# The low part of the weight tiles that ScalarE rounds, made by VectorE in place of GpSimd, in a hybrid recurrent decoder step

**Profile.** The page is one execution under the profiler, slowest core; times in us unless marked ns, Lnnn a source line. Parts: engine busy times, 40 slices in busy tenths (PEclk is TensorE's granted clock), DMA queues, the critical chain, the costliest instruction groups (busy, mean ns, idle before and its releaser), DMA issues. The chain is left out here.

```text
span 3049.7 us, 44510 instructions
## 1 busy us (share of the span) xinstructions
PE 2637.1 (86%) x19152; PEld 2351.1 (77%) x19152; DVE 1293.3 (42%) x1597; ACT 734.5 (24%) x930; POOL 761.6 (25%) x320
## 2 busy tenths in 40 slices
PE   5887899769988989999878877997699889899997
PEld 1765788558876979999836667876698669799996
DVE  2286354555453533331132954446444434333312
ACT  1322221242221332221123123113321222322211
POOL 1322111111022334443313312111111223344342
PEclk9998999889999989999989989998899999999998
DMA  6322111110123222222153311111001323222231
GB/s 221 97 83 71 54 38 42 65 42 21 36 77 101 99 72 91 91 91 85 64 182 111 101 50 52 49 44 53 31 29 39 98 87 105 69 91 91 83 92 62
DMA packets 68025, 233.30 MB, mean 77 GB/s; under 512 B 10736, under 2 KB 11248, under 8 KB 67312
## 3 DMA queue, kind: packets, MB, share of 16 engines
q1 hardware_dynamic: 60912, 214.88, 21.5%
q10 hardware_dynamic: 6912, 15.53, 1.5%
HBM read 219.03 MB, written 11.35 MB: 76 GB/s over the span
## 5 line engine op out<-in xcount | busy, mean ns | idle before, releaser
L514 POOL TENSOR_TENSOR ring_lo<-ring,w_hi 128x1024 fp32r<-128x1024 f32 x276 | 683.8, 2478 | 1602.7 <-ACT w_hi L1016 1449.6
L552 PE MATMUL gm<-H_hi,ring_lo 128*128 128x260 f32 x3456 | 746.5, 298 | 149.2 <-ACT GT L1236 62.9
L552 PE MATMUL gm<-H_hi,w_hi 128*128 128x260 f32 x3456 | 718.6, 290 | 4.0 <-ACT arena L1041 4.0
L552 PE MATMUL gm<-H_lo,w_hi 128*128 128x260 f32 x3456 | 718.8, 290 | 0.0
L552 PEld LDWEIGHTS gm<-H_hi,ring_lo 128*128 128x128 f32 x3456 | 559.7, 196 | 188.7 <-issue 117.3
L552 PEld LDWEIGHTS gm<-H_hi,w_hi 128*128 128x128 f32 x3456 | 552.5, 195 | 7.0 <-ACT arena L1041 5.6
L552 PEld LDWEIGHTS gm<-H_lo,w_hi 128*128 128x128 f32 x3456 | 553.6, 196 | 2.8 <-issue 2.6
L1016 ACT ACTIVATE w_hi<-ring 128x1024 fp32r<-128x1024 f32 x240 | 253.3, 1055 | 421.7 <-PE gm L552 221.7
L512 POOL TENSOR_TENSOR w_hi<-ring,CN 128x1024 fp32r<-128x1024 f32 x36 | 73.6, 2043 | 602.8 <-DMA ring<-wall 602.8
L593 PE MATMUL gm<-ring,CS 128*9 128x512 f32 x384 | 179.8, 611 | 10.0 <-DVE MOD L1746 7.3
L715 PE MATMUL mx<-arena 128*128 128x64 f32 x1408 | 166.4, 276 | 0.0
(11 more groups left out here) (338 smaller groups left out, 3247.8 us busy)
## 6 DMA issues: line engine op xcount, KB each, us to landing
ring<-wall SPq DMA_DIRECT2D x372, 512.0 KB, 3.5
WB<-wbranch SPq DMA_DIRECT2D x32, 256.0 KB, 3.6
xsave<-X SPq DMA_DIRECT2D x2, 2080.0 KB, 10.3
X<-xsave ACTq DMA_DIRECT2D x8, 520.0 KB, 5.1
arena<-states ACTq DMA_DIRECT2D x8, 512.0 KB, 4.4
sst<-arena ACTq DMA_DIRECT2D x8, 512.0 KB, 2.7
X<-xt SPq DMA_DIRECT2D x1, 2080.0 KB, 8.0
y<-H SPq DMA_DIRECT2D x1, 2080.0 KB, 6.4
```

The costliest lines, as they stand in the source:

```text
L514: pool.tensor_tensor(ring_lo[:, i % RING], ring[:, i % RING], hi.bitcast(F32), ALU.subtract).then_inc(parts_ready, 1)
L552: ins = pe.matmul(out[:, hf, 0:HALF], w[a][:, k, :], src[b][:, k, HALF * hf:HALF * (hf + 1)], start=first and a == "lo", stop=last and a == b)
```

**Old kernel.**

| what | before |
|---|---|
| median of 3 runs | 3056.24 us (3054.55 to 3059.46) |
| the profiled execution | 3051.79 us, span 3049.7 us |
| TensorE matmul busy | 2637.1 us (86%) |
| VectorE busy | 1293.3 us (42%) |
| ScalarE busy | 734.5 us (24%) |
| GpSimd busy | 761.6 us (25%) |
| GpSimd's subtractions, 276 | 683.8 us, mean 2478 ns |

**Computes.**

```python
def _block(x, c, st, pos, lb, p):
    mod = jax.nn.silu(c) @ p['ada_w'] + p['ada_b']
    sh1, sc1, g1, sh2, sc2, g2 = jnp.split(mod[:, None, :], 6, axis=-1)
    h = _rmsnorm(x, p['norm_mix_w']) * (1.0 + sc1) + sh1
    mix, new_st = _mixer(h, st, pos, lb, p)   # proj = h @ w_in; RWKV-7, retention, gated delta, HGRN2;
    x = x + g1 * mix                          # sum of sigmoid(gate_n) * (y_n @ w_branch_n), then @ w_out
    h = _rmsnorm(x, p['norm_ffn_w']) * (1.0 + sc2) + sh2
    gu = h @ p['w_gate_up']
    x = x + g2 * ((jax.nn.silu(gu[..., :D_FF]) * gu[..., D_FF:]) @ p['w_down'])
    return x, new_st
```

**Change tried.** VectorE makes the low part of every tile that ScalarE rounds, at the place of the plan where ScalarE rounds it, and waits there for ScalarE's rounding. GpSimd keeps the 18 tiles a layer that it rounds itself. TensorE waits on one of two semaphores, by who made the low part.

```diff
-                scalar_made = 0
+                made = 0
                 for j, (i, _) in enumerate(splits):
-                    wait_for_tile(pool, j)
-                    hi = w_hi[:, j % 2]
-                    if j in on_scalar:
-                        scalar_made += 1
-                        pool.wait_ge(hi_made, scalar_made)
-                    else:
+                    if j not in on_scalar:
+                        wait_for_tile(pool, j)
+                        hi = w_hi[:, j % 2]
+                        made += 1
                         pool.tensor_tensor(hi, ring[:, i % RING], zero, ALU.add).then_inc(pool_step, 1)
-                        pool.wait_ge(pool_step, j + 1 - scalar_made)
-                    pool.tensor_tensor(ring_lo[:, i % RING], ring[:, i % RING], hi.bitcast(F32), ALU.subtract
-                                       ).then_inc(parts_ready, 1)
+                        pool.wait_ge(pool_step, made)
+                        pool.tensor_tensor(ring_lo[:, i % RING], ring[:, i % RING], hi.bitcast(F32), ALU.subtract
+                                           ).then_inc(lo_by_pool, 1)
...
-                    pe.wait_ge(parts_ready, count.next(parts_ready))
-                    return {"hi": w_hi[:, (count.n[parts_ready.num] - 1) % 2], "lo": ring_lo[:, i % RING]}
+                    j = taken[0]
+                    taken[0] += 1
+                    done = lo_by_vector if j in on_scalar else lo_by_pool
+                    pe.wait_ge(done, count.next(done))
+                    return {"hi": w_hi[:, j % 2], "lo": ring_lo[:, i % RING]}
...
+                def low_part():
+
+                    while lowered[0] < len(splits) and lowered[0] not in on_scalar:
+                        lowered[0] += 1
+                    j = lowered[0]
+                    lowered[0] += 1
+                    if j < len(splits):
+                        i = splits[j][0] % RING
+                        dve.wait_ge(hi_made, count.next(hi_made))
+                        tt(ring_lo[:, i], ring[:, i], w_hi[:, j % 2].bitcast(F32), SUB).then_inc(lo_by_vector, 1)
...
-                for kind, n, m in plan:
+                for x, (kind, n, m) in enumerate(plan):
...
+                    if x in rounds_after and rounds_after[x]:
+                        low_part()
                 split_sum(KT - 1)
                 for m in range(KT):
                     dve.wait_ge(x_loaded[m // 2], 16)
                     residual(m, 2 * KT)
+                    low_part()
...
                     taken(tt(h2(AT[:, f % 2, :]), src, h2(GT[:, :]), MUL), done)
+                    low_part()
                     if f:
                         split_inner(f - 1, vector_step)
                     src, done = large_done()
                     taken(tt(h2(AT[:, f % 2, :]), src, h2(AT[:, f % 2, :]), MUL), done)
+                    low_part()
                 split_inner(FT - 1, x_ready)
+                first = len(splits) - FT
                 for m in range(KT):
+                    while lowered[0] < len(splits) and 8 * (lowered[0] - first) - 9 <= FT * m + FT - 1:
+                        low_part()
                     residual(m, 5 * KT)
```

More of the change, by code:

```diff
@@ L318, in build @@
                      "stored", "rope_loaded", "branch_ready", "x_ready", "rows_stored", "rows_ready",
-                     "hi_made", "pool_step", "parts_ready", "beta_split", "x_saved"] + [f"x_loaded{i}" for i in range(KT // 2)
+                     "hi_made", "pool_step", "lo_by_vector", "lo_by_pool", "beta_split", "x_saved"] + [f"x_loaded{i}" for i in range(KT // 2)
                      ] + [f"ring{i}" for i in range(RING)]:
@@ L333, in build @@
         rows_ready, rows_stored = s["rows_ready"], s["rows_stored"]
-        hi_made, pool_step, parts_ready, beta_split = s["hi_made"], s["pool_step"], s["parts_ready"], s["beta_split"]
+        hi_made, pool_step, beta_split = s["hi_made"], s["pool_step"], s["beta_split"]
+        lo_by_vector, lo_by_pool = s["lo_by_vector"], s["lo_by_pool"]
         x_saved, x_loaded = s["x_saved"], [s[f"x_loaded{i}"] for i in range(KT // 2)]
@@ L521, in _ @@
                 used = [0, 0]
+                taken = [0]
                 def operands(most=FILL, sem=operands_v):
@@ L1775, in _ @@
                 norm("norm_mix", 8, 0)
+                lowered = [0]
                 mixers = {HG: hgrn(), RW: rwkv(), GD: gdn(), RT: retention()}
-                for kind, n, m in plan:
+                for x, (kind, n, m) in enumerate(plan):
                     if kind == "mix":
```

**Predicted.** The prediction took TensorE's matmuls to bound the dense stages and mostly VectorE's chain to make TensorE idle in the mixers. There 9 us less and 20 us more gave net about 10 us more: 3065 us, range 3028 to 3098.

**Outcome.** The kernel needs nearly the same time, 0.27% more.

The kernel takes 3066.57 us after the change (median of 20 runs, 3057.55 to 3076.09) against 3056.26 us before (20 runs); the ratio is 1.0027, with a 95% interval of 1.0017 to 1.0037. That is 10.3 us more by the medians, 8.3 by the ratio, where 9 to 10 us more had been forecast.

A forecast was written before the change was run, and what follows sets the result against it.

The forecast's parts named there:

- TensorE sets the pace in the dense stages, and the low part fits there on VectorE: Dense stages: TensorE is busy 145.71 of 150 us, so VectorE's low part, sized at 1225 ns, fits there.
- the 74 dense tiles a layer bring nothing: Dense stages: products wait little for a low part, 37.9 us in the whole run, so moving about 74 tiles gains nothing.
- GpSimd's subtractions hold VectorE, by some 70 us in the mixers: Mixers: VectorE's SBUF operations are held while GpSimd subtracts, an estimated 70 us from the moved tiles.
- the 0.4 us an exchange: Mixers, where a hold is on the path: about even or some 0.4 us gained, 45 x 0.4 x one half, 9 us less.
- Where no hold was, VectorE adds 1.2 us and some 0.5 us of waiting, a quarter of it on the path, 20 us in all: Mixers, places without a hold: added work and waiting for ScalarE's rounding, 47 x 1.7 x one quarter, 20 us more.
- The rounding itself waits for the product: Mixers: ScalarE's rounding, for which VectorE would wait some 0.5 us, was said to wait for the product itself.
- The way to 3030 us: Mixers, strongest opposite case: 70 us of holds removed, new work hidden in VectorE's waits; faster by over 0.2% had chance 0.33.

**Why the prediction was right in its sum, and where its terms were off.**

The forecast was 3065 us, 9 to 10 us more than before; the kernel took 3066.57 against 3056.26 us. The direction and the size were right. The core of its mechanism was right as well: VectorE's order in the mixers becomes longer than what the end of GpSimd's holds gives back. But the terms were off on both sides, the clock was not among them, and that their sum came out within 2 us is in part luck: the loss of 20 us became 31.5 us in one mixer, and some 10 us were won in stages that had been priced at nothing.

- **TensorE sets the pace in the dense stages, and the low part fits there on VectorE.** Right where it was argued from: in the regular loop of the feed-forward ScalarE's instructions keep their distance in time to 0.01 us, and the low part, 1225 ns as sized, costs nothing there.
- **So the 74 dense tiles a layer bring nothing.** This step failed. With only these moved to VectorE the kernel took 3045.43 us against 3054.93, 0.26% less. The regular loops gave nothing, but two edges were shorter, where TensorE does wait for VectorE. At the turn from the gate and up products to the down product TensorE idled 3.17 us in place of 4.29 or 4.30 in each layer, in the three kernels that moved these tiles and in none of the four others that kept them on GpSimd. In front of the feed-forward's norm the last addition to the residual had been held to 2752 ns by a GpSimd subtraction that had begun 0.15 us earlier; unheld it takes 700, and the stretch around that norm was 3.4 and 3.0 us shorter than its 37.39 and 36.12. But it was as short in the kernels that moved other tiles or none, so how much of the 9.5 us is owed to moving the dense tiles isn't shown. A stage that is bound in its middle was taken as bound at its ends.
- **GpSimd's subtractions hold VectorE, by some 70 us in the mixers.** Right in kind, too small in size: AF_lo 2498 to 692 ns, the gate's addition 1714 to 700, 199 us of holding gone in all (294.0 us of new work, 94.9 us more busy time). With only the mixers' tiles moved, 112.8 us of new work made VectorE busy for 12.0 us more, so 100.8 us of holding went there. The Trainium skill's page "SBUF — State Buffer", section "Who interferes with whom", says the same: a VectorE instruction with two inputs in SBUF contends with a GpSimd instruction that reads SBUF, and the later one blocks. The trace agrees: the gate's product, with one input in PSUM, took 699 ns before and after. Where a hold lay on the path it was worth more than the 0.4 us an exchange that was estimated: the stretch from the RWKV mixer's end, with three moved tiles in the first layer, became 3.9 us shorter in each layer, with two waits of TensorE's in the first layer shorter by 1.5 us each and less time at the lower clock. It was as short with only the mixers' tiles moved.
- **Where no hold was, VectorE adds 1.2 us and some 0.5 us of waiting, a quarter of it on the path, 20 us in all.** This term was mis-sized. The loss is not spread evenly: the gated-delta mixer alone lost 14.7 and 16.8 us, half of it slower matmuls. One tile of the 120 that moved per layer, whose low part stands in front of the square of that mixer's output, makes VectorE wait 4.65 us and TensorE 6.08 us. With this tile alone moved the kernel took 3060.05 us against 3054.93, and the end of that mixer was 5.9 us longer in each layer; with all tiles but this one moved it was 4.2 and 5.5 us shorter than in the full change. The wait without the subtraction cost 3.6 of those 5.9 us.
- **The rounding itself waits for the product.** At the place that counts it did not. VectorE's finished output lets ScalarE issue five DMAs, which keeps it busy for about 3 us, and only then does ScalarE take out a projection and round. ScalarE was late in the kernel before, too; nobody on the chain had to wait for it there. This is read from the timelines; no run moves those DMAs.
- **Not in the prediction: the clock.** TensorE's busy time grew by 15.9 us for the same matmuls, with the granted clock at 0.936 after 0.940. In the gated-delta mixer added waits were followed by matmuls at the 1.2 GHz level in place of 2.4 GHz: of 5.91 us at the end of the mixer with the one tile moved, 2.8 were idle time and 3.1 slower matmuls; where one low part stands in front of the first inverse, 1.1 us of idle time was followed by 1.0 us of slower matmuls with that tile moved alone and by 4.3 in the full change.
- **The way to 3030 us: all 70 us of holding on the path, the new work hidden.** It did not come: more than 70 us of holding went, and the mixers' half alone was still 11.4 us slower. Its figure was no sum either; 70 us off 3056 would be 2986.

The main cause of the measured outcome: the mixers' low parts stand in VectorE's order in the gated-delta mixer, which became 31.5 us longer over the two layers, 15.6 us by idle time of TensorE and 15.9 by slower matmuls; the largest single part of this is one tile a layer that makes VectorE wait until ScalarE has issued its stores and loads, 11.8 us when it alone is moved and 9.7 us when it alone is left. Some 18 us come back in three other stretches: 7.7 at the end of the RWKV mixer, 4.3 at the turn to the down product, and 6.4 in front of the feed-forward's norm, of which the last came in every other kernel as well.

What stays open: the other 20 us that the gated-delta mixer lost are not split by a run, except that the tile in front of the first inverse costs 2.1 us a layer at its place when moved alone, where the full change is 5.5 us longer. No run lets VectorE make the costliest low part behind the square instead of in front of it, which would show whether the place alone is at fault. And a single trace carries some microseconds of clock from stretches that the change doesn't touch, so sums of stretches match the medians to a few microseconds only.

**What to carry to other kernels.**

When an instruction moves to another in-order engine, what it waits for moves with it: the new engine then inherits everything that stands ahead of the releaser in the releaser's own order, its DMA issues too, so look there at each place, and count the work only after that. Read a stage that is bound by one engine separately at its edges: the first and the last operation can still wait for an engine whose share of busy time is small. And price an added wait on TensorE's chain with the clock behind it, which in these runs added, at the place itself, from nothing to four times the idle time, and could come a stretch later.

**What the runs showed of the hardware that was not expected.**

Some tenths of a microsecond in the order of two engines decided 3 us. In the kernel before, GpSimd's subtraction began at 1109.88 us and VectorE's last residual addition at 1110.03, so the addition was the one to be held:

```profile
1110.03 2.75 DVE L1759 TENSOR_TENSOR X<-X,Y 128x520 f32<-128x520 f32 x1
...
1109.88 2.34 POOL L514 TENSOR_TENSOR ring_lo<-ring,w_hi 128x1024 fp32r<-128x1024 f32 x1 [3.91 <-ACT w_hi L1016]
```

With one tile a layer moved, far from this place, the addition began 0.21 us ahead of GpSimd, and the small operation behind it was held instead, on which nothing waited:

```profile
1117.57 0.70 DVE L1778 TENSOR_TENSOR X<-X,Y 128x520 f32<-128x520 f32 x1
1118.30 2.27 DVE L1344 SCALAR_TENSOR_TENSOR MOD<-MOD,PR 128x72 f32<-128x72 f32 x1
...
1117.78 2.70 POOL L518 TENSOR_TENSOR ring_lo<-ring,w_hi 128x1024 fp32r<-128x1024 f32 x1 [3.91 <-ACT w_hi L1024]
```

The norm's stretch took 37.39 and 36.12 us in the trace before, and 33.9 to 34.0 and 33.2 us in the traces of all seven other kernels, whoever made the low parts there. VectorE began its last residual in the kernel before 0.36 us later after the product than the one ahead of it (5.31 against 4.95 us of idle time); why, no run here shows. In the three kernels that moved the dense tiles GpSimd has nothing to subtract there; in the four others the order alone did it. One trace of the kernel before can't tell how often its own order is the bad one, so part of what each of these kernels won against it may be this order and not the change.
